# Attention values of a head pair and branch: one run in place of three pieces

**Trace summary.** One profiled execution on the slowest core, in us unless ns is written; L12 is line 12 of the kernel. 1 busy time (PEld: TensorE's weight loads), 2 busy tenths in 40 slices (PEclk: granted clock), 3 DMA queues, 4 the chain that ended last, 5 costly groups with the idle time before them and its releaser, 6 DMA issues. The chain is left out here.

```text
span 2228.9 us, 42190 instructions
## 1 busy us (share of the span) xinstructions
PE 2193.6 (98%) x16932; PEld 2003.3 (90%) x16932; DVE 1054.7 (47%) x1797; ACT 766.2 (34%) x1252; POOL 328.7 (15%) x411
## 2 busy tenths in 40 slices
PE   8999999999999999999999999999999999999998
PEld 8999999878645799999999999999765599999998
DVE  5442444344677554434444433444477854433442
ACT  4321322344565333213223222222355633222222
POOL 0000002101355210000020000003275430000002
PEclk9999999999999999999999999999999999999999
DMA  4332333333430223323332332332222123332332
GB/s 135 94 104 76 94 94 95 109 118 101 155 121 6 81 86 94 106 74 93 97 92 85 90 105 79 90 101 78 76 57 83 54 76 95 93 96 85 93 96 76
DMA packets 328215, 202.53 MB, mean 91 GB/s; under 512 B 11667, under 2 KB 308043, under 8 KB 328059
## 3 DMA queue, kind: packets, MB, share of 16 engines
q1 hardware_dynamic: 328122, 201.29, 30.4%
HBM read 194.74 MB, written 10.70 MB: 92 GB/s over the span
## 5 line engine op out<-in xcount | busy, mean ns | idle before, releaser
L175 DVE TENSOR_TENSOR w_lo<-w_stage,w_hi 128x1024 fp32r<-128x1024 f32 (+1 forms) x268 | 357.2, 1333 | 801.7 <-ACT w_hi L168 801.4
L168 ACT ACTIVATE w_hi<-w_stage 128x1024 fp32r<-128x1024 f32 (+1 forms) x278 | 314.1, 1130 | 709.1 <-PE y_ps L182 338.1
L180 PE MATMUL gate_ps<-h_hi,w_hi 128*128 128x260 f32 x1408 | 399.3, 284 | 3.5 <-DVE h_lo L204 3.5
L181 PE MATMUL gate_ps<-h_lo,w_hi 128*128 128x260 f32 x1408 | 398.8, 283 | 0.0
L180 PE MATMUL up_ps<-h_hi,w_hi 128*128 128x260 f32 x1408 | 398.1, 283 | 0.0
L180 PE MATMUL y_ps<-a_hi,w_hi 128*128 128x260 f32 x1408 | 398.1, 283 | 0.0
L181 PE MATMUL up_ps<-h_lo,w_hi 128*128 128x260 f32 x1408 | 398.0, 283 | 0.0
L182 PE MATMUL gate_ps<-h_hi,w_lo 128*128 128x260 f32 x1408 | 397.6, 282 | 0.0
L181 PE MATMUL y_ps<-a_lo,w_hi 128*128 128x260 f32 x1408 | 397.6, 282 | 0.0
L182 PE MATMUL y_ps<-a_hi,w_lo 128*128 128x260 f32 x1408 | 397.5, 282 | 0.0
L182 PE MATMUL up_ps<-h_hi,w_lo 128*128 128x260 f32 x1408 | 396.9, 282 | 0.0
(11 more groups left out here) (456 smaller groups left out, 3026.4 us busy)
## 6 DMA issues: line engine op xcount, KB each, us to landing
w_stage<-w_ffn_in SPq DMA_DIRECT2D x176, 512.0 KB, 3.7
w_stage<-w_ffn_out SPq DMA_DIRECT2D x64, 704.0 KB, 4.5
w_stage<-w_nsa_in SPq DMA_DIRECT2D x20, 512.0 KB, 3.6
w_stage<-w_dsa_in SPq DMA_DIRECT2D x16, 512.0 KB, 3.5
nsa_cmp_pages<-cache_nsa_cmp SPq DMA_DIRECT2D x16, 256.0 KB, 3.5
w_stage<-w_nsa_out SPq DMA_DIRECT2D x8, 512.0 KB, 3.7
w_stage<-w_dsa_out SPq DMA_DIRECT2D x8, 512.0 KB, 3.7
nsa_win_s<-state_nsa_win SPq DMA_DIRECT2D x1, 4080.0 KB
```

What stands on the lines that cost most here:

```text
L168: act.activation(e.w_hi[slot][:, 0:cols], e.w_stage[slot][:, 0:cols], ACT.Copy).then_inc(e.hi_done, 1)
L175: dve.tensor_tensor(e.w_lo[slot][:, 0:cols], e.w_stage[slot][:, 0:cols], e.w_hi[slot][:, 0:cols].bitcast(F32), ALU.subtract).then_inc(e.lo ...
L180: pe.matmul(out, w_hi, x_hi, start=first, stop=False)
L181: pe.matmul(out, w_hi, x_lo, start=False, stop=False)
```

**Old kernel.**

| | us |
|---|---|
| median of 3 runs | 2233.55 |
| lowest and highest run | 2229.86, 2234.53 |
| the profiled execution's own time | 2230.7 |
| its span | 2228.9 |
| PE busy in the span | 2193.6 (98%) |
| DVE / ACT / POOL busy | 1054.7 / 766.2 / 328.7 |

**Task.**

```python
    s = jnp.einsum('btkgd,btkmd->btkgm', qr, ks).astype(jnp.float32) * scale
    p = masked_softmax(s, smask[:, :, :, None, :])
    o_slc = jnp.einsum('btkgm,btkmd->btkgd', p.astype(vs.dtype), vs)
...
    p = masked_softmax(s, wmask[None, :, None, None, :])
    o_win = jnp.einsum('btkgl,blkd->btkgd', p.astype(vw.dtype), vw)
    g = gates.astype(o_cmp.dtype)
    return g[..., 0:1] * o_cmp + g[..., 1:2] * o_slc + g[..., 2:3] * o_win
```

**Patch.** The four value products of a pair are issued together in the iteration that turns tiles 0 and 1 of the next pair. Before, kc 0 stood there, kc 1 and 3 in the next iteration, kc 2 in the one after. The order of accumulation (0, 1, 3, 2) is kept, and no wait or buffer is changed.

```diff
                             compressed_values(s - 1)
                         if late is not None and s == 2:
                             late.copied.wait(pe, 1)
-                        values(s - 1, 0)
-                    if j == 2:
-                        values(s - 1, 1)
-                        values(s - 1, 3)
-                if j == 0 and s >= 2:
-                    values(s - 2, 2)
+                        for kc in (0, 1, 3, 2):
+                            values(s - 1, kc)
             if compressed is not None and (S - 1) % nb == 0:
                 compressed_values(S - 1)
             for kc in (0, 1, 3, 2):
```

**Predicted.** TensorE, issued back to back, was to wait for a chain through VectorE and GpSimd: three early NSA periods gain 1.2 us, twelve others and seven of DSA lose 6.2, leaving +5 us, so 2238.5 us, range 2230 to 2244.

**Effect.**

| | before | changed |
|---|---|---|
| median (us) | 2233.15 of 5 runs | 2242.74 of 5 runs |
| lowest to highest (us) | 2229.86 to 2234.53 | 2241.76 to 2245.3 |
| profiled execution's span (us) | 2228.9 | 2240.2 |

The medians of these runs differ by 9.6 us, a ratio of 1.0043. Against them the changed kernel is 11.6 us slower, which fits the two spans (11.3 us apart).

The account below looks back on a forecast made before the run.

Parts of the forecast that it names:

- TensorE is issued back to back before the change, so that order alone matters: Where the change acts, TensorE has no gaps between instructions, so order alone can matter; no product is removed.
- The run spares 0.39 us a period: Value products of a period: three pieces take 2.76 us, one run 2.37 us, sparing about 0.39 us of TensorE work.
- TensorE then waits about 0.7 us a period: Before tile 1's turn: TensorE arrives after 3.74 us, the chain lasts 4.67 us, tile 0's turns take perhaps 0.27 us.
- Net +0.3 us a period: Per head pair and branch: 0.39 us spared against a wait of about 0.7 us, so about 0.3 us slower.
- Three early periods with their opening turns gain 0.39 us each: Start of NSA: nine opening turns fill the hole in three periods, which gain 1.2 us in all.
- DSA loses 0.3 to 0.35 us in seven periods: Seven DSA periods lose 0.3 to 0.35 us each; with twelve other NSA periods the loss is 6.2 us.
- The other side: the wait vanishes because VectorE starts earlier: VectorE, idle during the long run, shortens the chain; 22 periods keep 0.3 us each, 6.6 us, giving 2227 us.

**Why the prediction was right in its direction and wrong in its size.**

A period is the work on one head pair and branch, its four tiles are groups of 128 queries, and a turn is the transposing of a tile's scaled rows on TensorE. The prediction had the kernel slower by 5 us; it became slower by 9.6 us (2233.15 to 2242.74), or by 11.6 against 2231.1, the median of 25 runs of the kernel before. The time lay near the upper end of the range of 2230 to 2244 us, which was wide enough to hold a growth of twice the forecast.

The main cause of the slowdown: the products that the change gathers had been standing between the turn of tile 2 and the turn of tiles 0 and 1, where they covered a chain of 4.67 us: VectorE's copy, maximum and reciprocal, then GpSimd's scaling. With them gone TensorE waits for the scaled tile 1: in NSA the turn of tiles 0 and 1 takes 1.63 us in place of 0.80. Taking GpSimd's scaling of tile 0 out of the changed kernel, which brings tile 1 earlier and leaves TensorE's work and VectorE's copies as they are, took 12.4 us off (2242.74 to 2230.29 us), while the same edit did nothing to the kernel before (2230.57 against 2231.1).

- *TensorE is issued back to back before the change, so that order alone matters.* Right for NSA: TensorE's list of waits has none for the scaling there, and with GpSimd's scaling of tile 0 left out of the kernel before two periods took 16.86 us, as with it.
- *The run spares 0.39 us a period.* Too much: it spares 0.31 us, 2.61 against 2.30 us by distances of starts. The 0.39 was a difference of shown durations, whose modelled ends overlap the next step by 0.06 or 0.07 us per piece; three pieces carry three such overlaps and the run one, which makes the 0.39 too large by 0.13. Some 0.05 us went the other way, since the first piece was taken as 1.03 us, as it is behind a compressed product, and is 1.08 in a period without one. The Trainium skill, page "TensorEngine Tiling (Array Packing)", section "Key Properties", says that a change of tiling mode drains TensorE; the value products use another tiling (128*64) than turns and scores, and with two breaks fewer the values took 0.31 us less. That agrees, though no run here shows the draining by itself.
- *TensorE then waits about 0.7 us a period.* The right wait, at the right instruction, but the turn of tiles 0 and 1 grew by 0.83 us (1.63 against 0.80). The forecast set the chain against TensorE's stretch from the turn of tile 2 to the turn of tiles 0 and 1, which was 5.34 us before and 3.76 us changed (3.74 forecast). But the chain was taken to end with the end of GpSimd's scaling, 4.67 us after the start of the turn of tile 2; the turn of tile 1 started 4.84 us after that start, 0.15 us behind the scaling's end (648.21 to 648.36).
- *Net +0.3 us a period.* This is the step that failed. Two terms of nearly the same size were subtracted, and both were off to the same side: 0.83 - 0.31 = +0.52 us from these two steps, and +0.54 by the whole period (8.54 against 8.00). Ten NSA periods from the second compressed product on took 89.78 us in place of 84.31, that is +5.5 us.
- *Three early periods with their opening turns gain 0.39 us each.* The idea held, the count and the size did not. Only two periods hold both opening turns and values, since the first three of the nine opening iterations have no values yet; these two, between the first two compressed products, took 18.49 in place of 19.04 us, 0.55 less in all against the forecast 1.2.
- *The end was left out.* In the last steps no scores of a following pair are left to issue. In the kernel before, the last two full periods shrank by this from 16.86 to 16.21 us; in the changed kernel, where the chain sets the pace, they took 17.95 us like the others. The NSA part after those ten periods grew by 2.4 us (25.46 to 27.86), where two ordinary periods would give 1.1.
- *DSA loses 0.3 to 0.35 us in seven periods.* The same step failed: its steady periods grew from 8.00 to 8.53 or 8.60 us, and from its first value product on DSA took 3.7 us more, not some 2.3.
- *The other side: the wait vanishes because VectorE starts earlier.* It cannot: VectorE idles 2.45 us for the turn of tile 2, which stands behind the long run. The run is part of the loop it was hoped to shorten.

Where the run stands decides its worth, not that it is one run. Moved to the step that turns tile 3, the same run gave 2234.39 us, a ratio of 1.0012 to the kernel before: the old wait was gone and a smaller one had come up before the turn of tile 3. In the two places tried, one run leaves one stretch uncovered; in NSA the three pieces had covered all.

Left open: an order with only two of the three pieces joined was not tried.

**What to carry to other kernels.**

When in-order work is gathered on a full engine, list the stretches it leaves and, for each, compare what remains in it with the chain of the other engines that ends there; a stretch of 5.34 us over a chain of 4.67 had only 0.67 us to give, and 1.6 us were taken. Take what a merge spares from distances of starts, not from durations with modelled ends, and where gain and loss nearly cancel, size both to a tenth of a microsecond or widen the range. Where two rows name two releasers of one wait, shorten one of them and see whether the wait goes.

**What the runs showed of the hardware that was not expected.**

A turn that waited for GpSimd started 0.14 or 0.15 us after the shown end of the scaling (in NSA at 648.21 to 648.36 us, in DSA at 1741.61 to 1741.75), which is half of what the merge spares in a period. And the time of GpSimd's scaling grows far less than its size: in NSA before, 128 columns took 447 ns in the mean and 512 took 768, 1.7 times as long for four times the columns. So the two small scalings of tile 0 cost 0.87 us of the 1.96 us that tiles 0 and 1 take in the chain; those of tile 1 alone took 1.09.
